# Six small moves in a two-layer encoder trunk: pick transposes, gate mixing, side loads, last spreading, flag load

### What does this kernel compute?

```python
for layer in range(DEPTH):                      # DEPTH = 2, SEQ = 256, D_MODEL = 1024
    xn = rms_norm(h, mix_norm_g[layer])
    a = xn @ w_in[layer]
    y_conv = conv_branch(...)                   # GLU, causal depthwise conv of 31 taps, LayerNorm, swish
    # gate-mixing branch (width 512)
    u, v = gelu(a)[..., :512], gelu(a)[..., 512:1024]
    v = layer_norm(v, ln_g, ln_b)
    mixed = einsum("gts,bnsgc->bntgc", masked(ws), v) + bs      # 4 groups, 128-position chunks
    y_sgu = (u * mixed) @ out_w
    y_attn = attn_branch(...)                   # 8 heads of 64, relative bias from a clipped table
    h = h + (gate0 * y_conv + gate1 * y_sgu + gate2 * y_attn) @ w_out[layer]
    xn = rms_norm(h, ffn_norm_g[layer])
    if layer % 2 == 0: h = h + swiglu(xn, wg, wu, wd)            # width 2816
    else:
        top_v, top_i = lax.top_k(xn @ router, 2)                 # 8 experts of width 3584
        combine = one_hot(top_i) weighted by softmax(top_v)
        for e in range(8): h = h + combine[:, e:e+1] * swiglu(xn, wg[e], wu[e], wd[e])
return rms_norm(h, final_norm_g)
```

### Which lines change?

The transposes of `pick` and all that follows from them move by one block (12 units); the gate mixing moves from unit step 19 to 21 on TensorE and, with it, three steps on VectorE and ScalarE. GpSimd waits for the third read of bank 0 by ScalarE before it writes the relative-bias rows to memory and issues the parameter loads of the first layer. The last spreading uses banks 6, 7, 0 and 1, one for each round, so no round waits for a read, and VectorE loads the flag ahead of its last two low parts of the expert's result, not behind them.

```diff
--- before.py
+++ after.py
@@ -51,6 +51,7 @@
 MOE_A_USES = (A_BASE[1] + MIX_A) // 2
 PAIR = 8
 LAST = NE - 1
+LAST_SPREAD = (6, 7, 0, 1)
 Y_USES = 9
 BRANCH_UNIT = [28, 40, 52]
 BRANCH_GATE = [8, 16, 0]
@@ -462,7 +463,7 @@
                         used(u)
                         for i in range(NT):
                             act.activation(v_att[:, i, :], bank[2 + i][:, :], ACT.Copy).then_inc(y_read[i], 1)
-                    if u == 20:
+                    if u == 23:
                         act.wait_ge(um_ready, layer + 1)
                         act.activation(sgu_hi, um, ACT.Copy).then_inc(um_hi, 1)
                     for b in range(3):
@@ -588,7 +589,7 @@
                         expert_hi(c, e)
                     if q == 3 and not (last and b == NJ - 1):
                         expert_silu(u0 + 12 * b, c, e)
-                    if b == 1 and q == 10:
+                    if b == 2 and q == 6:
                         act.wait_ge(pickT_made, at(NE * rnd + nth + 1, e, 1))
                         act.activation(pickT, bank[7][:, 0:T], ACT.Copy).then_inc(pickT_read, 1)
                     if b == 5 and q == 8 and not last:
@@ -829,7 +830,7 @@
                                                          rms[:, i:i + 1], ALU.subtract, ALU.mult))
                             order.link(dve.tensor_tensor(v, v, ln_gb[:, 0, :], ALU.mult))
                             dve.tensor_tensor(v, v, ln_gb[:, 1, :], ALU.add).then_inc(vn_ready, 1)
-                    if u == 19:
+                    if u == 22:
 
                         dve.wait_ge(mix_made, layer + 1)
                         for g in range(4):
@@ -842,7 +843,7 @@
                                 order.mark(ins)
                         dve.wait_ge(y_read[1], y0 + 2)
                         dve.tensor_tensor(um, um, uT[:, :, :], ALU.mult).then_inc(um_ready, 1)
-                    if u == 21:
+                    if u == 24:
                         dve.wait_ge(um_hi, layer + 1)
                         dve.tensor_tensor(sgu_lo, um, sgu_hi, ALU.subtract).then_inc(um_lo, 1)
                     for hd in range(HEADS):
@@ -1050,9 +1051,9 @@
                         spread_add(n, q - 10, e)
                     if b == 1 and q in (5, 6):
                         spread_add(n, q - 3, e)
-                    if b == 2 and q == 1 and not last:
+                    if b == 3 and q == 1 and not last:
                         build_pick(n + 1, e)
-                    if b == 3 and q == 0 and not last:
+                    if b == 4 and q == 0 and not last:
                         dve.wait_ge(row_made, at(LAST * rnd + 1, e, 1))
                         dve.tensor_copy(row_of_slot[:, :], bank[7][:, 256:257]).then_inc(row_ready, 1)
                     if b == 5 and q == 9 and not last:
@@ -1060,8 +1061,11 @@
                     if b == 5 and q == 10 and last:
                         expert_lo(c + 1, e, eh2_lo, eh2_hi)
                 if last:
+                    if rnd == 0:
+                        again = dve.value_load(flag[0:1, 0:1], min_val=0, max_val=1)
                     y_lo(ys + 2, None, 0)
                     y_lo(ys + 2, None, 1)
+                    return again if rnd == 0 else None
 
 
             order.mark(dve.memset(cin[:, :, 0:TAPS - 1], 0.0))
@@ -1147,11 +1151,11 @@
                 first_pair(rnd)
                 with dve.Fori(0, LAST) as e:
                     expert(rnd, e)
-                expert(rnd, None)
-
-            experts(0)
-            dve.wait_ge(flag_ready, 1)
-            again = dve.value_load(flag[0:1, 0:1], min_val=0, max_val=1)
+                if rnd == 0:
+                    dve.wait_ge(flag_ready, 1)
+                return expert(rnd, None)
+
+            again = experts(0)
             with dve.If(again > 0):
 
                 order.link(dve.tensor_copy(weight[:, :, 0:1], weight[:, :, NE:NE + 1]))
@@ -1162,7 +1166,7 @@
                 i, half = divmod(q, 2)
                 dve.wait_ge(last_spread, q + 1)
                 part = h[:, i, half * 512:(half + 1) * 512]
-                ins = dve.scalar_tensor_tensor(part, bank[6 + q % 2][:, :], weight[:, i, NE:NE + 1], part,
+                ins = dve.scalar_tensor_tensor(part, bank[LAST_SPREAD[q]][:, :], weight[:, i, NE:NE + 1], part,
                                                ALU.mult, ALU.add)
                 ins.then_inc(last_spread_read, 1)
 
@@ -1326,7 +1330,7 @@
                     return pe.matmul(bank[5][:, n * T:(n + 1) * T], ones[:, :], tile_sum, start=True, stop=True)
 
                 def extras(u):
-                    if u == 19:
+                    if u == 21:
                         sgu_mix()
                     if u == 41:
                         channel_mean(0).then_inc(mean_made, 1)
@@ -1417,16 +1421,17 @@
                                             pick[:, i, :], start=i == 0, stop=i == NT - 1)
                     ins.then_inc(gathered, 1)
 
-            def spread_round(n, q, e=None, done=(spread, spread_read)):
-
+            def spread_made(q, dst):
                 i, half = divmod(q, 2)
                 c = slice(half * 512, (half + 1) * 512)
+                pe.matmul(dst[:, :], pickT[:, i * P:(i + 1) * P], ye_hi[:, c], start=True, stop=False)
+                return pe.matmul(dst[:, :], pickT[:, i * P:(i + 1) * P], ye_lo[:, c], start=False, stop=True)
+
+            def spread_round(n, q, e=None):
+
                 if q >= 2:
-                    pe.wait_ge(done[1], at(4 * n + q - 1, e, 4))
-                for s, y in enumerate((ye_hi, ye_lo)):
-                    ins = pe.matmul(bank[6 + q % 2][:, :], pickT[:, i * P:(i + 1) * P], y[:, c],
-                                    start=s == 0, stop=s == 1)
-                ins.then_inc(done[0], 1)
+                    pe.wait_ge(spread_read, at(4 * n + q - 1, e, 4))
+                spread_made(q, bank[6 + q % 2]).then_inc(spread, 1)
 
             def find_rows(n, m, e):
 
@@ -1510,9 +1515,9 @@
                         if b == 1 and half == 0:
                             spread_round(n, 2, e)
                             spread_round(n, 3, e)
-                        if b == 1 and half == 1:
+                        if b == 2 and half == 0:
                             turn_pick(n, e)
-                        if b == 2 and half == 1 and not last:
+                        if b == 3 and half == 1 and not last:
                             find_rows(n, LAST * rnd, e)
                         if b == 5 and half == 1 and not last:
                             turn_slots(LAST * rnd, e)
@@ -1596,7 +1601,7 @@
             pe.wait_ge(pickT_read, NE + 1)
             for q in range(4):
                 pe.wait_ge(ye_lo_s, 2 * NE + 1 + q % 2)
-                spread_round(0, q, done=(last_spread, last_spread_read))
+                spread_made(q, bank[LAST_SPREAD[q]]).then_inc(last_spread, 1)
 
 
         @block.gpsimd
@@ -1614,6 +1619,7 @@
             order.mark(pool.tensor_copy(extv[:, 0:127], extv[:, 127:128].to_broadcast([L * HEADS, 127])))
             order.link(pool.tensor_copy(extv[:, 319:384], extv[:, 318:319].to_broadcast([L * HEADS, 65])))
 
+            pool.wait_ge(a_read[0], 3)
             pool.dma_start(scratch, extv[:, 0:384].unsqueeze(1).to_broadcast([L * HEADS, COPIES, 384]))\
                 .then_inc(rel_out, 16)
```

### Where does the old version spend its time?

One profiled execution on the slowest core, in us unless ns is written; L12 is line 12 of the kernel. 1 busy time (PEld: TensorE's weight loads), 2 busy tenths in 40 slices (PEclk: granted clock), 3 DMA queues, 4 the chain that ended last, 5 costly groups with the idle time before them and its releaser, 6 DMA issues.

```text
span 1701.7 us, 28115 instructions
## 1 busy us (share of the span) xinstructions
PE 1653.2 (97%) x9304; PEld 1438.6 (85%) x9304; DVE 1418.8 (83%) x1714; ACT 1166.9 (69%) x1470; POOL 163.9 (10%) x140
## 2 busy tenths in 40 slices
PE   7899999999998999999999999999999999999996
PEld 7889999999897999788888888888888888888885
DVE  6998766555699876699999998999999998989996
ACT  4676544444466754478878878878878878788784
POOL 1534000000043411000000000000000000000001
PEclk9999999999999999999999999999999999999998
DMA  9865656666575457499999999999999999999992
GB/s 292 204 177 146 200 160 186 185 185 185 148 182 154 136 164 219 129 347 384 368 352 381 367 344 388 368 344 382 368 355 376 368 357 376 357 371 368 356 371 94
DMA packets 318057, 476.10 MB, mean 280 GB/s; under 512 B 14832, under 2 KB 162320, under 8 KB 317984
## 3 DMA queue, kind: packets, MB, share of 16 engines
q1 hardware_dynamic: 314752, 464.58, 79.9%
q0 software_dynamic: 3232, 10.58, 2.1%
HBM read 472.61 MB, written 2.49 MB: 279 GB/s over the span
## 4 chain that ended last, share of the span: by engine, by line
PE 87%; DVE 8%; issue 2%; ACT 2%; DMA 1%; SPq 1%; DVEq 0%; ACTq 0%
PE bank L1190 27%; PE bank L1192 27%; PE bank L1191 27%; DVE wlo L684 2%; DVE cacc L793 2%; PE bank L1451 1%; ACT whi L400 1%; DMA raw<-in_w_in_dram 1%; PE bank L1427 1%; PE bank L1299 1%; PE bank L1319 0%; SPq L273 0%; DVE h L1021 0%; DVE root L715 0%; PE bank L1287 0%
## 5 line engine op out<-in xcount | busy, mean ns | idle before, releaser
L684 DVE TENSOR_TENSOR wlo<-raw,whi 128x1024 fp32r<-128x1024 f32 x882 | 1060.0, 1229 | 207.0 <-ACT whi L400 192.6
L400 ACT ACTIVATE whi<-raw 128x1024 fp32r<-128x1024 f32 x882 | 927.4, 1059 | 318.9 <-PE bank L1192 302.8
L1190 PE MATMUL bank<-whi,br_ab 128*128 128x512 f32 x968 | 383.2, 396 | 1.3 <-DVE br_ab L988 1.1
L1192 PE MATMUL bank<-whi,br_ab 128*128 128x512 f32 x968 | 378.1, 391 | 0.0
L1191 PE MATMUL bank<-wlo,br_ab 128*128 128x512 f32 x968 | 377.4, 390 | 0.0
L1190 PE MATMUL bank<-x_hi,whi 128*128 128x256 f32 x1056 | 302.9, 287 | 8.4 <-ACT stat L448 5.0
L1191 PE MATMUL bank<-x_lo,whi 128*128 128x256 f32 x1056 | 299.6, 284 | 0.0
L1192 PE MATMUL bank<-x_hi,wlo 128*128 128x256 f32 x1056 | 299.5, 284 | 0.0
L1192 PEld LDWEIGHTS bank<-whi,br_ab 128*128 128x128 f32 x968 | 182.1, 188 | 38.6
L1190 PEld LDWEIGHTS bank<-whi,br_ab 128*128 128x128 f32 x968 | 182.3, 188 | 37.4 <-issue 1.2
L1190 PEld LDWEIGHTS bank<-x_hi,whi 128*128 128x128 f32 x1056 | 203.2, 192 | 12.1 <-issue 9.3
(11 more groups left out here) (222 smaller groups left out, 1417.6 us busy)
## 6 DMA issues: line engine op xcount, KB each, us to landing
raw<-in_moe_w_gate_dram SPq DMA_DIRECT2D x224, 512.0 KB, 5.5
raw<-in_moe_w_up_dram SPq DMA_DIRECT2D x224, 512.0 KB, 6.0
raw<-in_moe_w_down_dram SPq DMA_DIRECT2D x224, 512.0 KB, 5.2
raw<-in_w_in_dram SPq DMA_DIRECT2D x104, 512.0 KB, 4.1
raw<-in_ffn_w_gate_dram SPq DMA_DIRECT2D x22, 512.0 KB, 3.9
raw<-in_ffn_w_up_dram SPq DMA_DIRECT2D x22, 512.0 KB, 3.8
raw<-in_ffn_w_down_dram SPq DMA_DIRECT2D x22, 512.0 KB, 3.6
raw<-in_w_out_dram SPq DMA_DIRECT2D x16, 512.0 KB, 4.2
```

The lines of the kernel that those rows point to most:

```text
L400: act.activation(whi[:, u % SPLIT, :], raw[:, u % RAW, :], ACT.Copy).then_inc(hi_made, 1)
L684: dve.tensor_tensor(wlo[:, u % SPLIT, :], raw[:, u % RAW, :], whi[:, u % SPLIT, :], ALU.subtract).then_inc(lo_made, 1)
L1190: pe.matmul(out_ap, a[0], b[0], start=first, stop=False)
L1192: return pe.matmul(out_ap, a[1], b[0], start=False, stop=last)
```

### How long did it take before?

| what | value |
|---|---|
| time, median of 3 | 1704.5 us (1704.44 to 1704.52) |
| the profiled execution, its time and its span | 1703.41 us, 1701.7 us |
| busy over the span: PE, DVE, ACT, POOL | 97%, 83%, 69%, 10% |
| 820 to 1640 us (experts): busy PE, DVE, ACT | 814.25, 755.20, 655.27 us of 820 |
| the same stretch: DMA busy share, rate | 1.00, 365 GB/s |
| in it, longest waits in total: ACT split (L400) for PE; DVE split (L684) for ACT | 140.8 us in 413; 53.3 us in 100 |
| one DVE split (L684), mean; one ACT split (L400), mean | 1.229 us; 1.059 us |
| chain: gate mixing (L1287, 16 matmuls) of the first layer | starts at 82.80 us, lasts 3.39 us |
| chain: scores of head 0 (L1299), after units 20 and 21 | start at 91.93 us |
| DMA, 0 to 100 us: side loads that the moved wait stands ahead of | rel_rows 384 KB, four parameter loads of 256 KB |
| DMA, 0 to 60 us in 40 slices | 260 to 380 GB/s in most of the first 45 us |
| GpSimd's row fetch: L1705, L1706 | 1.262 us, 2.002 us |

### What was expected?

TensorE was taken to bound the kernel in the expert stage. The terms 7.5 + 3.2 + 4 + 3.3 sum to 18 us off; with some given back, the forecast was 1688 us, range 1683 to 1696.

### Did it help?

Faster: a run takes 0.98% less time than it did.

The changed kernel takes 1687.39 us (median of 4 runs, 1687.31 to 1689.12), the kernel before 1704.47 us in the same comparison. The ratio is 0.9902, 95% interval 0.9891 to 0.9914: 17.1 us or 1.0% faster.

What follows compares the result with a forecast made beforehand.

Steps and rivals of the forecast that it cites:

- The expert stage: Eight experts: the transposes of pick no longer wait 0.8 us each for the last spreading add; 7.5 us off.
- the later row fetch: Expert stage: about 20 units of 1.36 us ahead of its use, against some 13 us for GpSimd and landing.
- The rival that the full DMA queues hold the stage: Full DMA queues (share 1.00) hold the expert stage, its gain vanishes; with 5 us stalls elsewhere 1710 us; slower: chance 0.02.
- The side loads: Kernel start: 1.4 MB moved behind the first weights shortens ScalarE's and TensorE's waits; 4 us off.
- The gate mixing: TensorE's 5.3 us LayerNorm wait per layer: 2.8 - 1.2 = 1.6 us gained each, 3.2 us in both.
- unit 20 fills the wait: Gate mixing: two units later, unit 20 (2.8 us) runs in TensorE's wait for VectorE's LayerNorm.
- The fear that VectorE's postponed reads crowd the heads: Behind the gate mixing: postponed VectorE reads crowd the heads, so some of the 18 us is given back.
- The last spreading: Kernel end: flag load moved ahead, no read waits; four adds end near 1690.6, not 1693.92; 3.3 us off.

### Why the forecast time was right, and where its terms were not

The main cause of the measured gain is the pick transposes. In each of the eight experts TensorE stood still for up to 0.8 us until VectorE's last spreading add was done; with the drained pipeline its next matmul started 1.20 us after the one before it, and now 0.24 us after it. Moving the transposes one block later, alone, took 8.5 us of the 17.1 us (1704.79 to 1696.28 us), and afterwards TensorE waits for nothing in the expert stage: 820.00 us busy in 820, against 814.25. Second are the side loads, sent later: alone 6.7 us. The gate mixing and the last spreading gave 0.5 and 1.3 us.

- **The expert stage, forecast 7.5 us off because TensorE bounds it: right**, 8.5 us. The forecast that the later row fetch still comes in time held too: in the changed kernel it is issued at 789.87 us, lands 8.4 us later (median; the forecast's estimate was 10 us), and TensorE first uses its rows at 813.9 us without a wait. The rival that the full DMA queues hold the stage fell: ScalarE waits for TensorE, not for weights, before and after.
- **The side loads, forecast 4 us: mechanism right, term too small.** With the loads moved alone, the kernel gained 6.7 us (interval of the ratio 0.9947 to 0.9975, 4.3 to 9.0 us). The forecast took 4 us out of TensorE's wait of 5.0 us for ScalarE's first read, and 4.7 us of that wait went (5.0 to 0.3 us). It left out the clock. TensorE had been granted a mean clock of 0.83 between 20 and 30 us, at the lower of its two levels (1.2 GHz) behind the idle time, and 1.00 once the idle time was gone: behind the wait its 256-column matmuls started every 0.21 us up to about 27.6 us instead of every 0.12 us, some 13 of them, another 1.2 us. Together that is the 5.9 us by which the gate's LayerNorm ends earlier in the changed kernel.
- **The gate mixing, forecast 1.6 us per layer because unit 20 (2.8 us) fills the wait and the next split costs 1.2 us: the price of the split was wrong, and the clock was left out.** The step "unit 20 fills the wait" held: TensorE does it ahead of the wait. But the split of unit 21 took 2.29 us. GpSimd's convolution add had started 0.11 us before it (76.69 us, 1.31 us long), and the split ended 1.09 us after that add did. The change itself brought the two together: in the kernel before, GpSimd's next add began only at 92.79 us, and the four splits behind the LayerNorm took 4.62 us together, against 5.69 us now.

  So TensorE's wait fell by 0.66 us in each layer (5.34 to 4.68 us) and not by 1.6 us, and the part alone measured 1704.25 against 1704.79 us, interval of the ratio 0.9989 to 1.0008. In the traces the first layer gains 0.5 us, and all that lies between its first scores and the experts, the second layer's gate mixing included, 0.2 us. The lower clock behind the wait, granted in both kernels, moved from one piece of work to another: the 16 matmuls of the mixing fell from 3.39 to 1.78 us, while unit 21, now first behind the wait, took 4.5 us and not 2.87. With the add held back until that split was made, the split took 1.23 us, the wait another 1.07 us less in each layer, and the kernel 1684.38 instead of 1687.39 us. Even then the first layer's gate mixing started only 0.45 us earlier, 0.17 us of it from before the split, as unit 21 took 5.26 us with more of it at the lower clock; and 1.6 us of the 4.0 us between the two traces came from a higher clock ahead of the experts. So even with a split of 1.2 us the first layer would have gained some 0.8 us (0.5 + 0.3), not the forecast's 1.6.

  The trace agrees with the Trainium skill's page "SBUF — State Buffer", section "SBUF: two separate sides": a VectorE operation with two SBUF inputs and a GpSimd operation that reads SBUF lock their shared port pair for a whole instruction, and the later one blocks. Here the add ends at 78.00 us, and 78.00 + 1.14 us is the split's end, 79.1 us.
- **The fear that VectorE's postponed reads crowd the heads, for which the forecast kept back some 1.5 us of its 18: not borne out.** With the mixing moved alone TensorE shows no new wait behind it.
- **The last spreading, forecast 3.3 us because VectorE's late start comes from the flag load: wrong cause.** Moving the load took 0.43 us of the gap ahead of VectorE's first add (3.21 to 2.78 us). Nearly all of the rest is the branch over the second pass: with it and the code that it jumps over taken out, the gap is 0.21 us and the kernel 1684.95 instead of 1687.39 us. The four banks did what was forecast, the eight matmuls run through, but VectorE isn't there to read them; the part alone gave 1.3 us.

The sum came out at 18 us forecast and 17.1 us measured since the side loads and the transposes gave 3.7 us more than their terms and the other two 4.7 us less. That these errors nearly cancel is luck: only the transposes came out near their term, and the forecast had no reason for the others to balance.

### What carries over to other kernels?

A short wait of the bounding engine that returns in each turn of a loop is worth moving even at 0.8 us: find it in that engine's waits, and move what waits, not what it waits for. Filling a wait with the next piece of work only pays if what that piece needs isn't queued behind the same busy engine: here the new wait was for the same VectorE and nearly as long (4.68 us after 5.34 us). And an "issue" gap has to be priced by taking its suspects out one by one; the load that stood in the gap was 0.43 of its 3.21 us. And what a wait costs is more than its idle time where the clock falls behind it.

### What did the runs show of the hardware?

- VectorE's 128x1024 split (a subtraction) takes 2.29 us beside a GpSimd add that started just before it, and 1.23 us without. Two operations of the LayerNorm show the same in the changed kernel: the one at 71.44 us (L832) takes 1.67 us beside an add at 70.94 us, and the next of its kind 0.69 us; the one at 74.14 us (L829) 1.30 us beside an add at 73.88 us, against 0.54 us.
- GpSimd pays as well: its add takes 2.19 us when it starts at 77.93 us, just behind a VectorE split's start, and 1.31 us where it starts 0.11 us ahead of one.
- A branch of VectorE that jumps over the second pass costs 2.57 us at the end of the kernel, where the chain of waits runs through it, with no wait that the profile shows.
- A DMA busy share of 1.00 at 365 GB/s was no sign of a limit: the rate rose to 369 GB/s at the same share once TensorE asked for more.
- Side transfers of 1.4 MB beside the first weights cost 5.9 us up to the gate mixing, more than their own time at the 290 GB/s of that stretch (4.8 us), since the wait that they caused also lowered TensorE's clock. In the kernel's time it was 6.7 us, with 4.3 to 9.0 us inside the interval.
- The lower clock behind a wait is not the same from run to run: with the side loads moved alone the mean clock from 70 to 95 us was 0.86, in the kernel before 0.93, though TensorE waited 5.3 us ahead of the gate mixing in both.
